# A hybrid decoder step on one core: weight splits placed behind the updates of a triangular solve, and single tiles in place of pairs between the blocks

## The edit

Five edits, in the order of the diff:
- `first` (TensorE): for the first three row tiles all products of slot `base` are made, then those of slot `base + 1`; then both for each tile. The lower weights of `base + 1` are waited for after the third tile instead of near the end. The products with the activations' lower halves come last, for both slots.
- Mixer, TensorE: `cumulated` stands ahead of `qk_norms`.
- `norm_first` and `between` (VectorE): the lower half of slot `base + 1` is made ahead of normalising tile 3 (`norm_first`) or tile 2 (`between`), instead of at the end. In `between` the tiles are scaled and added one by one; before, tiles 2 and 3, 4 and 5, 6 and 7 were taken as pairs.
- Mixer, VectorE: the splits of slots 10 to 14 stand behind `update(1)` to `update(5)`; `sample_conv(1)`, all of `rotate`, `m_rows` and the `qi` product stand ahead of `update(1)`, `update(2)`, `update(3)` and `update(5)`.
- Behind the output projection (VectorE): the split of the second SwiGLU block's first slot stands ahead of the last four `add_squares`.

```diff
@@ first @@
-                slot_ready(l, base)
-                for k in range(KT):
-                    hold(sem("hdn_high"), tr * 8 + k + 1)
-                    part(k)
-                    if k == 2:
-                        hold(sem("weights_high"), l * N_POS + base + 2)
-                        for j in range(k):
-                            upper_part(j)
-                    if k > 1:
-                        upper_part(k)
-                for half in range(2):
-                    hold(sem("hdn_low"), tr * 2 + half + 1)
-                    for t in range(2):
-                        for k in range(4 * half, 4 * half + 4):
-                            g = mm(outs[0][t], high(base)[:, cols(k, t)], yR[:, k, :], False, k == KT - 1)
-                        if half:
-                            g.then_inc(sem(dones[0]), 1)
-                for t in range(2):
-                    for k in range(KT):
-                        mm(outs[1][t], high(base + 1)[:, cols(k, t)], yR[:, k, :], False, False)
-                slot_ready(l, base + 1)
-                for t in range(2):
-                    for k in range(KT):
-                        g = mm(outs[1][t], ringR[:, (base + 1) % RING][:, cols(k, t)], hdnR[:, k, :], False, k == KT - 1)
-                    g.then_inc(sem(dones[1]), 1)
+                def part(k, n):
+                    wl, wh = ringR[:, (base + n) % RING], high(base + n)
                     for t in range(2):
+                        c = slice(k * 256 + t * P, k * 256 + t * P + P)
+                        mm(outs[n][t], wh[:, c], hdnR[:, k, :], k == 0, False)
+                        mm(outs[n][t], wl[:, c], hdnR[:, k, :], False, False)
+
+                slot_ready(l, base)
+                for k in range(3):
+                    hold(sem("hdn_high"), tr * 8 + k + 1)
+                    part(k, 0)
+                slot_ready(l, base + 1)
+                for k in range(3):
+                    part(k, 1)
+                for k in range(3, KT):
+                    hold(sem("hdn_high"), tr * 8 + k + 1)
+                    part(k, 0)
+                    part(k, 1)
+                for n in range(2):
+                    wh = high(base + n)
+                    for t in range(2):
+                        for k in range(KT):
+                            if k % 4 == 0 and n + t == 0:
+                                hold(sem("hdn_low"), tr * 2 + k // 4 + 1)
+                            g = mm(outs[n][t], wh[:, k * 256 + t * P:k * 256 + t * P + P], yR[:, k, :], False, k == KT - 1)
+                        g.then_inc(sem(dones[n]), 1)
@@ mixers, TensorE @@
+                cumulated()
                 qk_norms()
-                cumulated()
@@ norm_first, VectorE @@
                 for k in range(KT):
+                    if k == 3:
+                        lower_weights(0, 1)
                     normed(0, 0, k)
                 low_halves(0)
-                lower_weights(0, 1)
@@ between, VectorE @@
-                for ks in ((k,) for k in range(KT)) if last else ((0,), (1,), (2, 3), (4, 5), (6, 7)):
-                    n = len(ks)
-                    ys, xs = (v[:, ks[0]:ks[0] + n, :] for v in (y, x))
-                    link(l, TT(ys, ys, bc(rrow[:, :], 1, n), ALU.mult))
-                    TT(xs, xs, ys, ALU.add).then_inc(sem("x_done"), n)
+                for k in range(KT):
+                    link(l, TT(y[:, k, :], y[:, k, :], rrow[:, :], ALU.mult))
+                    TT(x[:, k, :], x[:, k, :], y[:, k, :], ALU.add).then_inc(sem("x_done"), 1)
                     if not last:
...
+                        if k == 2:
+                            lower_weights((tr + 1) // 3, after)
...
                 if not last:
                     low_halves(tr + 1)
-                    lower_weights((tr + 1) // 3, after)
@@ mixers, VectorE @@
                 mask(1)
+                sample_conv(1)
+                update(1)
                 weights(10)
-                update(1)
-                sample_conv(1)
                 mask(2)
-                rotate_sine()
+                rotate()
+                update(2)
                 weights(11)
-                update(2)
-                rotate()
                 mask(3)
+                m_rows()
+                update(3)
                 weights(12)
-                update(3)
-                m_rows()
                 keys_in("gdn", 4, 5)
                 mask(4)
+                update(4)
                 weights(13)
-                update(4)
                 probs("gdn", (4, 5))
                 keys_in2("gdn", 6)
                 mask(5)
                 probs2("gdn", 4)
                 decayed("gdn")
-                weights(14)
-                update(5)
                 dve.wait_ge(sem("conv_silu"), l1 * NC)
                 TT(qi[:, :, :], bc(big[:, QT["ssd"], P:T], 1, 2), er[:, 0:2, :], ALU.mult).then_inc(sem("qi_ready"), 1)
+                update(5)
+                weights(14)
@@ after the output projection, VectorE @@
+                lower_weights(l, POS_FFN[1])
                 for m in range(4, KT):
                     add_squares(l, 1, m)
-                lower_weights(l, POS_FFN[1])
```

More of the change, by code:

```diff
@@ L625, in first @@
             def first(l, tr, base, outs, dones):
-                def cols(k, t):
-                    return slice(k * 256 + t * P, k * 256 + t * P + P)
-                def part(k):
+                def part(k, n):
+                    wl, wh = ringR[:, (base + n) % RING], high(base + n)
                     for t in range(2):
-                        mm(outs[0][t], high(base)[:, cols(k, t)], hdnR[:, k, :], k == 0, False)
-                        mm(outs[0][t], ringR[:, base % RING][:, cols(k, t)], hdnR[:, k, :], False, False)
@@ L635, in upper_part @@
-                def upper_part(k):
-                    for t in range(2):
-                        mm(outs[1][t], high(base + 1)[:, cols(k, t)], hdnR[:, k, :], k == 0, False)
-                slot_ready(l, base)
-                for k in range(KT):
-                    hold(sem("hdn_high"), tr * 8 + k + 1)
-                    part(k)
-                    if k == 2:
-                        hold(sem("weights_high"), l * N_POS + base + 2)
-                        for j in range(k):
-                            upper_part(j)
-                    if k > 1:
-                        upper_part(k)
@@ L1941, in between @@
                     TT(s0[:, :], s0[:, :], urow[:, :], ALU.add).then_inc(sem("sum_ready"), 1)
-                for ks in ((k,) for k in range(KT)) if last else ((0,), (1,), (2, 3), (4, 5), (6, 7)):
-                    n = len(ks)
-                    ys, xs = (v[:, ks[0]:ks[0] + n, :] for v in (y, x))
-                    link(l, TT(ys, ys, bc(rrow[:, :], 1, n), ALU.mult))
-                    TT(xs, xs, ys, ALU.add).then_inc(sem("x_done"), n)
+                for k in range(KT):
+                    link(l, TT(y[:, k, :], y[:, k, :], rrow[:, :], ALU.mult))
+                    TT(x[:, k, :], x[:, k, :], y[:, k, :], ALU.add).then_inc(sem("x_done"), 1)
                     if not last:
-                        if ks[0] == 0:
+                        if k == 0:
                             dve.wait_ge(sem("r2_ready"), tr + 2)
-                        dve.wait_ge(sem("x_done"), KT * (tr + 1) + ks[-1] + 1)
-                        for k in ks:
-                            normed(tr + 1, 6 * l + 2 * p + 2, k)
+                        if k == 2:
+                            lower_weights((tr + 1) // 3, after)
+                        dve.wait_ge(sem("x_done"), KT * (tr + 1) + k + 1)
+                        normed(tr + 1, 6 * l + 2 * p + 2, k)
                 if not last:
                     low_halves(tr + 1)
-                    lower_weights((tr + 1) // 3, after)
             def layer_parameters(l):
@@ L2153, in update, with rotate @@
                         TT(XX2[:, 1, :], XX2[:, 1, :], ps[:, 7, 3 * NS:4 * NS], ALU.subtract).then_inc(sem("x_level"), 1)
-                def rotate_sine():
+                def rotate():
                     dve.wait_ge(sem("rotated"), l1)
+                    rq = big[:, RET_T:RET_T + 4, :]
                     TT(sine3, ps[:, 4:7, 0:T], bc(C("sin"), 1, 3), ALU.mult)
                     TT(lnr[:, :], ps[:, 7, 0:T], C("sin"), ALU.mult).then_inc(sem("rotated_read"), 1)
-                def rotate():
                     dve.wait_ge(sem("rotated_read"), l1)
-                    rq = big[:, RET_T:RET_T + 4, :]
                     link(l, TT(rq, rq, bc(C("cos"), 1, 4), ALU.mult))
```

## The computation

```python
hdn = rmsnorm(x, ns[0])
x = x + 0.5 * rmsnorm(swiglu(hdn, p['ffn_w_gate'][0], p['ffn_w_up'][0], p['ffn_w_down'][0]), ns[1])
hdn = rmsnorm(x, ns[2])
mix, st_new = token_mixers(hdn, pos, p, st, chunk)
x = x + rmsnorm(mix, ns[3])
hdn = rmsnorm(x, ns[4])
x = x + 0.5 * rmsnorm(swiglu(hdn, p['ffn_w_gate'][1], p['ffn_w_up'][1], p['ffn_w_down'][1]), ns[5])
```

## Where the time went without the edit

| | |
|---|---|
| median of 3 runs | 1515.77 us (1511.68 to 1516.64) |
| profiled execution, its own time | 1511.68 us |
| its span, first to last instruction | 1509.9 us |
| mean granted clock of TensorE | 0.931 of 2.4 GHz |
| TensorE busy | 1403.9 us (93%), 11544 products |
| VectorE busy | 846.8 us (56%) |
| ScalarE busy | 581.8 us (39%) |
| read from memory | 186.32 MB |

### One profiled run, no edit

The page is one execution under the profiler, slowest core; times in us unless marked ns, Lnnn a source line. Parts: engine busy times, 40 slices in busy tenths (PEclk is TensorE's granted clock), DMA queues, the critical chain, the costliest instruction groups (busy, mean ns, idle before and its releaser), DMA issues.

```text
span 1509.9 us, 28278 instructions
## 1 busy us (share of the span) xinstructions
PE 1403.9 (93%) x11544; PEld 1336.9 (89%) x11544; DVE 846.8 (56%) x1283; ACT 581.8 (39%) x837; POOL 108.3 (7%) x157
## 2 busy tenths in 40 slices
PE   5999998999997889999989999989999987999996
PEld 4899997999975879999979999979998676999995
DVE  4455546756444685554575554576662557555455
ACT  4333334553231543333443333447323335333342
POOL 5400000000020440000000000000000230000000
PEclk9999999999985879999989999999998768999997
DMA  7855454432311455554445554534241216555450
GB/s 207 172 166 167 143 171 133 130 123 86 99 38 26 85 162 164 162 164 136 137 150 161 160 166 146 157 110 141 85 123 49 47 14 118 168 167 167 134 173 32
DMA packets 205948, 193.86 MB, mean 128 GB/s; under 512 B 29380, under 2 KB 203924, under 8 KB 205728
## 3 DMA queue, kind: packets, MB, share of 16 engines
q1 hardware_dynamic: 200432, 184.50, 40.6%
q0 software_dynamic: 4496, 6.09, 2.6%
q10 hardware_dynamic: 928, 1.95, 0.4%
HBM read 186.32 MB, written 6.19 MB: 128 GB/s over the span
## 4 chain that ended last, share of the span: by engine, by line
PE 86%; DMA 5%; DVE 4%; ACT 2%; issue 1%; SPq 1%; ACTq 0%; DVEq 0%
PE ps L608 84%; DMA ring<-in_ffn_w_up 3%; PE ps L611 2%; DMA ring<-in_ffn_w_gate 1%; DMA big<-in_x_prompt 1%; SPq L564 1%; DVE y L1889 1%; DVE ring_r L1880 0%; DVE x L1946 0%; DVE y L1945 0%; ACT whigh_r L1445 0%; DMA arena<-in_state_ret 0%; DVE big L2325 0%; DVE big L2324 0%; ACT lnr L1463 0%
## 5 line engine op out<-in xcount | busy, mean ns | idle before, releaser
L1880 DVE TENSOR_TENSOR ring_r<-ring,whigh_r 128x2048 fp32r<-128x2048 f32 x168 | 376.0, 2240 | 354.1 <-ACT whigh_r L1445 354.0
L1445 ACT ACTIVATE whigh_r<-ring 128x2048 fp32r<-128x2048 f32 x168 | 314.5, 1872 | 369.5 <-PE ps L608 354.8
L608 PE MATMUL ps<-hdn,ring_r 128*128 128x288 f32 x2016 | 333.1, 299 | 0.0
L608 PE MATMUL ps<-hdn,whigh_r 128*128 128x288 f32 x1920 | 314.3, 302 | 4.9 <-DVE ring_r L1880 4.8
L608 PEld LDWEIGHTS ps<-hdn,ring_r 128*128 128x128 f32 x2016 | 295.4, 192 | 0.0
L608 PEld LDWEIGHTS ps<-hdn,whigh_r 128*128 128x128 f32 x1920 | 276.7, 192 | 7.8 <-issue 6.3
L608 PE MATMUL ps<-y_r,whigh_r 128*128 128x288 f32 x1792 | 274.6, 297 | 0.0
L608 PEld LDWEIGHTS ps<-y_r,whigh_r 128*128 128x128 f32 x1792 | 251.4, 189 | 0.0
L608 PE MATMUL ps<-big_r,whigh_r 128*128 128x288 f32 x832 | 138.2, 302 | 8.2 <-DVE arena_r L1880 8.2
L608 PEld LDWEIGHTS ps<-big_r,whigh_r 128*128 128x128 f32 x832 | 121.1, 193 | 9.8 <-issue 9.0
L608 PE MATMUL ps<-big_r,ring_r 128*128 128x288 f32 x704 | 111.6, 300 | 0.0
(11 more groups left out here) (424 smaller groups left out, 1329.2 us busy)
## 6 DMA issues: line engine op xcount, KB each, us to landing
ring<-in_ffn_w_gate SPq DMA_DIRECT2D x44, 1024.0 KB, 5.4
ring<-in_ffn_w_up SPq DMA_DIRECT2D x44, 1024.0 KB, 5.5
ring<-in_ffn_w_down SPq DMA_DIRECT2D x32, 1024.0 KB, 5.0
ring<-in_w_in SPq DMA_DIRECT2D x30, 1024.0 KB, 5.3
ring<-in_ffn_w_down SPq DMA_DIRECT2D x16, 768.0 KB, 4.3
ring<-in_w_out SPq DMA_DIRECT2D x8, 1024.0 KB, 5.2
cst<-in_const POOLq DMA_DIRECT2D x1, 1953.5 KB, 9.9
big<-in_x_prompt ACTq DMA_DIRECT2D x2, 512.0 KB, 8.8
```

The lines of the kernel that those rows point to most:

```text
L608: return pe.matmul(out, lhsT, rhs, start=start, stop=stop, **k)
L1445: A(high(pos)[:, 0:rows * 256], ring[:, s, 0:rows * 256], ACT.Copy)\
L1880: return TT(out, in_, high, ALU.subtract)
```

## Expected

TensorE was taken to bound the kernel (busy 93%, 86% of the chain). Terms 24.9 + 3.9 + 16 + 8.0 + 1.9 = 54.7 us on 1511.7 gave 1566.4, forecast as 1570 for the median, range 1543 to 1590.

## On the chip

New time over old: 1.0317, so slower.

| | before | after |
|---|---|---|
| median | 1515.35 us (4 runs, 1511.68 to 1516.64) | 1572.18 us (4 runs, 1557.24 to 1580.87) |
| ratio, 95% interval | | 1.0317 [1.0261, 1.0373] |
| profiled execution, own time and span | 1511.68, 1509.9 us | 1556.96, 1555.1 us |
| mean granted clock | 0.931 | 0.923 |

The change makes the kernel slower by 3.2%: the ratio is 48 us, and the interval reaches from 40 to 57. So the excess of about 47 to 48 us is known better than the 1572, which is a median of four scattered runs: thirteen executions of the changed kernel are on record, from 1551.91 to 1580.87 us, and their median is 1561.09. The ratio compares executions in the fast state alone, which leaves out the one of 1580.87.

A forecast was written before the change was run, and what follows sets the result against it.

The forecast's parts named there:

- Splits behind the updates: Mixer, tiles 20 to 28: TensorE waits for five later splits per layer, 12.5 us each layer, 24.9 for both.
- Rival 3: Mixer's second half: transfers keep their own time and take up the delay, so not slower, 1516 or 1510; chance 0.04.
- `cumulated`: Mixer: TensorE stands waiting for G before the norms, 1.94 us per layer, 3.9 for both.
- The clock: Behind the mixers' twelve new waits: clock falls to 0.50, 1.6 us charged for ten, 16 us; bounds 0 and 24.
- rival 1: Mixer waits: as forecast, but clock stays up or half are absorbed; 1554 at the median, down to 1535; chance 0.12.
- The transitions: Five transitions between blocks: moved split and single tiles delay TensorE 1.6 us each, 8.0 in all; bounds 3.5 and 11.2.
- The squares: Behind the output projection: split delays the last four `add_squares` by 1.9 us in layer 0, hidden in layer 1.
- the late root: Layer 1, behind the output projection: second root waits on ScalarE behind the next slot's upper half, hiding the 1.9 us.
- The start: First transition (`norm_first`): costs 0, as TensorE is always behind the tiles; bounds -1.5 and +1.5 by the clock.
- The single tiles: `between`, VectorE: without fused pairs, scaling, adding and normalising take 1.42 us for each tile.

The follow-up runs named there:

- experiment 5: Kernel before with only VectorE's new mixer order (splits of slots 10 to 14 behind the updates): 1541.64 us, ratio 1.0204.
- filled kernel: Changed kernel with unread products put into the six new TensorE waits of each mixer: 1552.55 us, ratio 1.0276 against the kernel before.
- experiment 8: Kernel before with 18 unread products in each of five transitions, while TensorE waits for the first normalised tile: 1511.95 us, ratio 0.9991.
- experiment 10: Kernel before with single tiles in `between` in place of pairs, nothing else: 1506.72 us, ratio 0.9956.
- experiment 12: Kernel before with unread products (8, 11, 28 and 12) in four pauses of each mixer's second half: 1500.59 us, ratio 0.9921.

## Afterwards

### Why the prediction was right

The forecast was 1570 (1543 to 1590), slower with 0.96; the median came at 1572.18. The main mechanism, waits for the splits that nothing takes up again, is the one forecast; the clock, the transitions and the squares were mis-sized, and their errors partly cancel. Step by step:

- **Splits behind the updates.** Forecast 3.06, 3.16, 3.16, 1.71 and 1.36 us, shown 2.99, 3.08, 3.08, 1.63 and 1.18. Sum 23.9 for 24.9. The method, end of the update plus one split plus the step to the first product, all from rows, was good to 0.1 to 0.2 us. The instructions moved ahead of the updates cost nothing, as said: the waits end at the splits. Rival 3 (the delay is taken up later) fell: experiment 5 loses all of it.
- **`cumulated`.** Forecast 1.94, shown 2.00 in each layer.
- **The clock.** 16 us were charged: ten falls in twelve waits at 1.6, each wait to be followed by a clock of 0.50. This step was sized too high. In three profiles of kernels with all twelve waits there were 6, 6 and 10 falls; in layer 0 of the changed kernel the clock stayed at 1.00 behind five of six. What is left of the measured 47.2 to 48.0 without the waits (27.9), the transitions (9.9) and the squares (3.7) is 5.7 to 6.5, and filling the waits gave back 5 to 11. So the clock costs about 6 by this sum, and no more than 11 by the filled kernel's profiles, not 16: some way towards rival 1, which had it at nothing.
- **The transitions.** Forecast 1.6 each, 8.0. Shown, from the first product to the end of `first`: +1.96 and +2.12 in layer 0, +1.15, +2.15 and +2.50 in layer 1, 9.9 in all; so this step was sized too low, within its bounds. Alone they measured 6.8 (3.8 to 9.8). The third takes a smaller step because before, too, it took longer (17.67 us against 16.65 to 16.70).
- **The squares.** Forecast +1.9 in layer 0, hidden in layer 1. Shown +1.9 in both: the late root that was to hide it was one execution's. The landing of the slot moves by more than that from execution to execution, which I had only as a bound.
- **The start.** Forecast 0. It is 0.2 to 2.7 lower in all kernels but that of experiment 8 (+0.4), with the edit or without it, so it is most likely the profiled execution of the kernel before that was late there.
- **The single tiles** were charged with 1.42 us a tile inside the transitions. That is what the rows show, and yet alone they made the kernel faster (experiment 10). This part of the step misjudged what they are worth for the whole; the cause is open.

That the forecast for the median came so near is in part luck. The sum of 54.7 was 7 us above the measured 48, as a clock charged 10 too high outweighed transitions and squares charged 4 too low, and the four runs of the result lay 11 us above the median of all thirteen.

### What to carry to other kernels

A piece of work that VectorE did in a pause cost nothing here; the same piece behind an instruction for which TensorE's next product is about to wait cost its whole length each time, and the length can be read off two timelines ahead of any run. Charge the clock's part as a chance for each wait, not as a certainty, and only where TensorE and no other engine sets the pace. Cut the span at points that each kernel has, and compare stage by stage: stages without an edit tell how far a difference can be trusted. And a wait seen in one profile may be that execution's own, as the late root of layer 1 was (10.41 us for 7.65): look for it in a second profile before a sum counts on it.

### What the runs showed of the hardware

**The same wait is followed by a fall in one execution and by none in another.** Each of the 14 profiled kernels has four waits of 2.04 to 2.06 us for `arena_r`. In 38 of the 56 the clock was 0.50 for some 3.4 us at its end or behind it, in 18 it stayed at 1.00 (911.99 and 909.87 above). Of the eight waits of 2.99 us all were followed by a fall, of sixteen of 3.08 us twelve, of eight of 1.63 us none, and of eight of 1.18 us four. Length alone doesn't decide. The Trainium skill ("TensorE: Matmul & The Clock Gate", section "What's actually happening") says that the gate's look at the engine runs freely and isn't reset when a kernel starts. The 38 of 56 agree with it, though no run here tests it.

**The scatter between executions follows the clock.** Over the 27 runs of the kernel before in the last session, the times go from 1505.68 to 1522.25 us and the mean clocks from 0.933 to 0.923, and a straight line through them falls by 13 us for 0.01 of clock, with a good deal of scatter about it. For this span 0.01 of mean clock is 30 us at 0.50 in place of 1.00, half of which is 15.

**Work that is thrown away can be worth its time.** 59 unread products in each mixer made the kernel 12 us faster (experiment 12); they lie in pauses, and the clock behind them is higher. In the transitions the same means raised the clock (mean 0.941 for 0.930) and gained nothing that can be told, as TensorE then waits for tiles instead (experiment 8).
